# One line of first transfers, and the norm of a core's own tokens moved into the third tile

## The edit

SP's list is put in another order: the first columns of tiles 0 and 1 as before, then weight chunk 1 (which ACT issued before), the rest of tile 0, chunk 2, the rest of tile 1, chunks 3 to 7, tile 2, and only then gate weights, own tokens and constants. ACT, DVE, POOL and PE have their lists changed to fit. ACT and DVE go through all weight chunks before they touch gate weights or own tokens. The matmul that sums the own squares over partitions moves from tiles 0 and 1, behind chunk 4, to the middle of tile 2, and each history tile's sum of squares comes one place later, the last behind chunk 5 of tile 6. POOL makes the low part of tile 3 before that of the own tokens. The arithmetic is unchanged.

```diff
@@ -385,10 +385,10 @@
         OUT_BANK = (7, 2, 3, 4) * 2
         FIRST_MORE = {J_MORE: ((kv_done, HT + 1), (xh_sq, HT)), J_MORE + NMORE[0] + NMORE[1]: (at("outer_done"), (xh_ssq, HT))}
         WARM_UP = 14
-        OWN_NORM_AFTER = 5
         GATES_AFTER = 4
         SUMS_AFTER = 4
-        SUMS_IN = {2: (0,), 3: (1, 2), 4: (3,), 5: (4, 5), 6: (6,)}
+        SUMS_IN = {2: (), 3: (0, 1), 4: (2,), 5: (3, 4), 6: (5,)}
+        LAST_SUM_AFTER = 6
         OWN_BREAKS = (3, 5, 6)
         WV_POOL = (0, 1, 2)
         WV_BREAK = 4
@@ -444,18 +444,16 @@
             load_first(0)
             sp.dma_start(vecs[:], vecs_d).then_inc(vecs_in, 16)
             load_first(1)
+            load_chunk(1)
             load_hist(0)
+            load_chunk(2)
             load_hist(1)
-            load_chunk(2)
+            for j in range(3, J_Q):
+                load_chunk(j)
+            load_hist(2)
             sp.dma_start(wg_raw[:], w_g_d).then_inc(wg_in, 16)
-            load_chunk(3)
-            load_chunk(4)
             sp.dma_start(x_own[:], x_own_d).then_inc(x_own_in, 16)
-            load_chunk(5)
-            load_hist(2)
             sp.dma_start(consts[:], consts_d).then_inc(consts_in, 16)
-            load_chunk(6)
-            load_chunk(7)
             for j in range(3, HT):
                 load_hist(j)
             for j in range(J_Q, J_MORE):
@@ -507,14 +505,14 @@
                 pool.wait_ge(*at("first_hi", j + 1))
                 pool.tensor_tensor(xh_mov[j][:, 1, 0:K1], xh_raw[:, j, 0:K1], xh_mov[j][:, 0, 0:K1].bitcast(F32), ALU.subtract)\
                     .then_inc(ev["first_lo"], 1)
-            for j in range(3):
+            for j in range(4):
                 hist_lo(j)
             pool.wait_ge(vecs_in, 16)
             pool.tensor_copy(ubuf[:, :, 0:BUF], vec("buf").rearrange("p (g t) -> p g t", g=G)).then_inc(ev["ubuf_first"], 1)
             pool.wait_ge(*at("own_xn_hi"))
             pool.tensor_tensor(xn_mov[:, :, 1, :], own_f[:, :, C0:E], xn_mov[:, :, 0, :].bitcast(F32), ALU.subtract)\
                 .then_inc(ev["own_xn_lo"], 1)
-            for j in range(3, HT):
+            for j in range(4, HT):
                 hist_lo(j)
 
 
@@ -601,7 +599,6 @@
 
             act.dma_start(raw_chunk(0)[:, 0:W], w_kv_d[0, :, 0:W]).then_inc(half_in, 16)
             act.dma_start(raw_chunk(0)[:, W:KV], w_kv_d[0, :, W:KV]).then_inc(ring_in[0], 16)
-            act.dma_start(raw_chunk(1), w_kv_d[1]).then_inc(ring_in[1], 16)
             act.wait_ge(*at("ones_set"))
             act.activation(warm[:], eps[:], ACT.Sqrt).then_inc(ev["tables"], 1)
             first_hi(0)
@@ -612,47 +609,40 @@
             hi(1)
             hist_hi(0)
             hist_hi(1)
-            hi(2)
-
+            for j in range(2, J_Q):
+                hi(j)
+            hist_hi(2)
+            act.wait_ge(x_own_in, 16)
+            act.activation(sq_own, x_own[:], ACT.Square).then_inc(ev["own_sq"], 1)
             act.wait_ge(*at("wg_scaled"))
             act.wait_ge(*at("rows_zeroed"))
             act.activation(wg_row[:, :, 0:H], wg_f[:, :, 0:H], ACT.Copy).then_inc(ev["wg_hi"], 1)
             act.activation(wg_row[:, :, 32:32 + H], wg_f[:, :, H:2 * H], ACT.Copy).then_inc(ev["wg_hi"], 1)
-            hi(3)
-            hi(4)
-
-            act.wait_ge(x_own_in, 16)
-            act.activation(sq_own, x_own[:], ACT.Square).then_inc(ev["own_sq"], 1)
-            hi(5)
-            hist_hi(2)
-            hi(6)
-            act.wait_ge(*at("own_ssq_sum"))
-            act.wait_ge(*at("ones_set"))
-            act.activation(own_rstd[:], ps[:, 7, 0:E], ACT.Sqrt, bias=eps[:], scale=1.0 / D).then_inc(ev["own_std"], 1)
-            hi(7)
             hist_square(0)
-            act.wait_ge(*at("own_xn"))
-            act.activation(xn_mov[:, :, 0, :], own_f[:, :, C0:E], ACT.Copy).then_inc(ev["own_xn_hi"], 1)
             hist_keys(0)
             hist_keys(1)
             hist_hi(3)
+            act.wait_ge(*at("own_ssq_sum"))
+            act.activation(own_rstd[:], ps[:, 7, 0:E], ACT.Sqrt, bias=eps[:], scale=1.0 / D).then_inc(ev["own_std"], 1)
             hist_square(1)
+            act.wait_ge(*at("own_xn"))
+            act.activation(xn_mov[:, :, 0, :], own_f[:, :, C0:E], ACT.Copy).then_inc(ev["own_xn_hi"], 1)
             hist_square(2)
             hist_hi(4)
+            hist_keys(2)
             hist_square(3)
-            hist_keys(2)
             hist_hi(5)
+            hist_keys(3)
             hist_square(4)
-            hist_keys(3)
             hist_hi(6)
-            hist_square(5)
-            hist_square(6)
             hist_keys(4)
             act.wait_ge(*at("rows_out"))
             act.activation(gi[:, 0, :], own_rows[0:H], ACT.Identity, bias=rows("b_row", 0, H))
             act.activation(gf[:, 0, :], own_rows[32:32 + H], ACT.Identity, bias=rows("b_row", 32, H))
             act.activation(gi[:, 1, :], own_rows[64:64 + H], ACT.Copy)
             act.activation(gf[:, 1, :], own_rows[96:96 + H], ACT.Copy).then_inc(ev["gates_rows"], 1)
+            hist_square(5)
+            hist_square(6)
             hist_keys(5)
             act.wait_ge(xh_sum, HT)
             act.activation(hist_rstd[:, 0, :], ps[:, 7, SSQ_COL:SSQ_COL + HT], ACT.Sqrt, bias=eps[:], scale=1.0 / D)\
@@ -790,46 +780,53 @@
             dve.wait_ge(vecs_in, 16)
             lo(0)
             lo(1)
+            for j in range(2, J_Q):
+                lo(j)
             dve.wait_ge(wg_in, 16)
             dve.tensor_tensor(wg_f[:], wg_raw[:], along(vec("g_mix"), 2 * H), ALU.mult).then_inc(ev["wg_scaled"], 1)
-            lo(2)
-            lo(3)
-            lo(4)
+            dve.wait_ge(*at("own_sq"))
+            dve.tensor_reduce(own_rstd[:], sq_own.rearrange("p k t -> p t k"), AX.X, ALU.add).then_inc(ev["own_ssq"], 1)
+            hist_gates(0)
+            hist_values(0)
             dve.wait_ge(*at("wg_hi"))
             dve.tensor_tensor(wg_row[:, :, 64:64 + H], wg_f[:, :, 0:H], wg_row[:, :, 0:H].bitcast(F32), ALU.subtract)\
                .then_inc(ev["wg_lo"], 1)
             dve.tensor_tensor(wg_row[:, :, 96:96 + H], wg_f[:, :, H:2 * H], wg_row[:, :, 32:32 + H].bitcast(F32),
                               ALU.subtract).then_inc(ev["wg_lo"], 1)
-            dve.wait_ge(*at("own_sq"))
-            dve.tensor_reduce(own_rstd[:], sq_own.rearrange("p k t -> p t k"), AX.X, ALU.add).then_inc(ev["own_ssq"], 1)
-            lo(5)
-            lo(6)
-            lo(7)
+            hist_gates(1)
+            hist_values(1)
+            hist_sum(0)
             dve.wait_ge(*at("own_std"))
             dve.reciprocal(own_rstd[:], own_rstd[:]).then_inc(ev["own_rstd"], 1)
             dve.wait_ge(*at("own_rstd"))
             dve.tensor_tensor(own_f[:], x_own[:], across(own_rstd[:], KT), ALU.mult).then_inc(ev["own_xn"], 1)
-            hist_gates(0)
-            hist_values(0)
             dve.wait_ge(*at("own_xn"))
             dve.tensor_tensor(hn[:], own_f[:], along(vec("g_mix"), E), ALU.mult).then_inc(ev["own_hn"], 1)
-            hist_gates(1)
-            hist_values(1)
-            hist_sum(0)
             hist_sum(1)
+            hist_gates(2)
+            hist_values(2)
+            sample_product(0)
+            sample_product(1)
             hist_sum(2)
-            for k in range(2):
-                sample_product(k)
-            for j in range(3, HT):
-                if j == GATES_AFTER + 1:
-                    dve.wait_ge(*at("gates_done"))
-                    dve.tensor_reduce(own_rows[:], ps[0:96 + H, 7, 0:2 * N].rearrange("q (a t) -> q t a", a=2), AX.X, ALU.add)\
-                       .then_inc(ev["rows_out"], 1)
-                hist_sum(j)
-                hist_gates(j - 1)
-                hist_values(j - 1)
-                for k in range(2 * (j - 2), min(2 * (j - 1), KT)):
-                    sample_product(k)
+            sample_product(2)
+            hist_gates(3)
+            hist_values(3)
+            hist_sum(3)
+            sample_product(3)
+            sample_product(4)
+            dve.wait_ge(*at("gates_done"))
+            dve.tensor_reduce(own_rows[:], ps[0:96 + H, 7, 0:2 * N].rearrange("q (a t) -> q t a", a=2), AX.X, ALU.add)\
+               .then_inc(ev["rows_out"], 1)
+            hist_gates(4)
+            hist_values(4)
+            hist_sum(4)
+            sample_product(5)
+            sample_product(6)
+            hist_gates(5)
+            hist_values(5)
+            hist_sum(5)
+            sample_product(7)
+            hist_sum(6)
 
             f_own, i_own = gf[:, 0, CHUNK], gi[:, 0, CHUNK]
             dve.wait_ge(*at("gates_rows"))
@@ -1173,13 +1170,13 @@
             for _ in range(WARM_UP):
                 pe.matmul(ps[:, 7, 0:P], ones[:], ones[:], start=True, stop=True)
 
-            kv_tokens((0, 1), range(0, OWN_NORM_AFTER), end=False)
-            pe.wait_ge(*at("own_ssq"))
```

(15 more changed lines are left out.)

## What the kernel has to compute

```python
hn = rmsnorm(x, g_mix)                       # x * rsqrt(mean(x*x) + eps) * g_mix
proj = jnp.einsum('btd,dc->btc', hn, w_in)
q, k, v, o, gates, u = ...                   # columns of proj; k is scaled by dh ** -0.5
gates = gates + b_gate
h_cell, C1, n1, m1 = mlstm_chunkwise(q, k, v, gates[..., :H], gates[..., H:], C0, n0, m0, chunk)
h_m = head_rmsnorm(h_cell, g_head) * o
p = ...                                      # causal window means of u, a linear map per group
x = x + jnp.concatenate([h_m, p], -1) @ w_out
h2 = rmsnorm(x, g_ffn)
x = x + (silu(h2 @ w_gate) * (h2 @ w_up)) @ w_down
y = rmsnorm(x, g_final)
```

## Baseline

| | before |
|---|---|
| time, median of 3 runs | 288.47 us (288.15 to 289.36) |
| the profiled execution: its own time | 288.69 us |
| the profiled execution: span of its slowest core | 286.8 us |
| spans of the eight cores | 285.3 to 286.8 us |
| granted TensorE clock of the eight cores, means | 0.985 to 0.997 |
| PE busy | 274.1 us (96%) |
| DVE, ACT, POOL busy | 109.9, 64.3, 38.5 us |
| tiles 0 and 1 on PE end, tile 2 begins | 35.56 us after the start |
| PE waits between 0 and 90 us | 2.9, 1.4 (at the start), 0.7, 0.4 us |

### Its profile

The page is one execution under the profiler, slowest core; times in us unless marked ns, Lnnn a source line. Parts: engine busy times, 40 slices in busy tenths (PEclk is TensorE's granted clock), DMA queues, the critical chain, the costliest instruction groups (busy, mean ns, idle before and its releaser), DMA issues.

```text
span 286.8 us, 5638 instructions; the slowest of 8 cores (285.3 to 286.8 us)
## 1 busy us (share of the span) xinstructions
PE 274.1 (96%) x2137; PEld 262.2 (91%) x2137; DVE 109.9 (38%) x227; ACT 64.3 (22%) x127; POOL 38.5 (13%) x42
## 2 busy tenths in 40 slices
PE   7599999999999999999999999999999999999990
PEld 7579999999999879999999999999999999999980
DVE  1286788695620347152842042222222222000003
ACT  4376436131203110000314240000000002101010
POOL 2153234330000015103212100000000000000000
PEclk9899999999999999999999999999999999999996
DMA  5995215545400007999999999999999999910001
GB/s 141 313 325 194 73 23 162 185 149 146 134 14 0 0 2 184 235 348 325 346 337 334 125 117 262 327 317 356 340 338 316 292 350 337 331 49 2 0 0 74
DMA packets 18098, 56.68 MB, mean 198 GB/s; under 512 B 3348, under 2 KB 3608, under 8 KB 18072
## 3 DMA queue, kind: packets, MB, share of 16 engines
q1 hardware_dynamic: 17488, 54.75, 62.5%
q10 hardware_dynamic: 584, 1.59, 2.6%
HBM read 55.20 MB, written 1.12 MB: 196 GB/s over the span
## 4 chain that ended last, share of the span: by engine, by line
PE 91%; DMA 4%; DVE 2%; SPq 1%; issue 0%; DVEq 0%; ACT 0%; ACTq 0%
PE ps L1084 35%; PE ps L1163 30%; PE ps L1367 14%; PE ps L1310 5%; DMA wg_raw<-w_g 4%; PE ps L1241 2%; DVE kv_lo L737 1%; PE ps L1197 0%; PE ps L1093 0%; PE ps L1170 0%; DVE rstd L1071 0%; PE ps L1299 0%; PE ps L1260 0%; PE ps L1268 0%; PE ps L1248 0%
## 5 line engine op out<-in xcount | busy, mean ns | idle before, releaser
L1163 PE MATMUL ps<-kv_hi,xh_mov 128*128 128x512 f32 x336 | 63.5, 325 | 3.3 <-ACT xh_mov L588 2.9
L1163 PEld LDWEIGHTS ps<-kv_hi,xh_mov 128*128 128x128 f32 x336 | 52.4, 191 | 8.8 <-issue 3.8
L1084 PE MATMUL ps<-xn,more 128*128 128x129 f32 x446 | 50.6, 274 | 0.0
L1084 PEld LDWEIGHTS ps<-xn,more 128*128 128x128 f32 x446 | 50.2, 191 | 0.0
L1163 PE MATMUL ps<-kv_lo,xh_mov 128*128 128x512 f32 x168 | 36.3, 326 | 0.7 <-DVE kv_lo L737 0.7
L1163 PEld LDWEIGHTS ps<-kv_lo,xh_mov 128*128 128x128 f32 x168 | 28.4, 193 | 3.4 <-issue 0.8
L1084 PE MATMUL ps<-xn,ring 128*128 128x129 f32 x256 | 28.9, 274 | 0.0
L1084 PEld LDWEIGHTS ps<-xn,ring 128*128 128x128 f32 x256 | 28.7, 191 | 0.0
L1367 PE MATMUL ps<-hid,more 128*128 128x129 f32 x236 | 26.7, 274 | 0.0
L1367 PEld LDWEIGHTS ps<-hid,more 128*128 128x128 f32 x236 | 26.5, 191 | 0.0
L1060 DVE TENSOR_TENSOR gu<-ps,rstd 128x258 f32<-128x258 f32 x22 | 9.4, 426 | 43.7 <-PE ps L1084 43.5
(11 more groups left out here) (225 smaller groups left out, 256.9 us busy)
## 6 DMA issues: line engine op xcount, KB each, us to landing
more<-w_gu SPq DMA_DIRECT2D x28, 512.0 KB, 18.5
ring<-w_gu SPq DMA_DIRECT2D x16, 512.0 KB, 18.9
more<-w_down SPq DMA_DIRECT2D x11, 512.0 KB, 18.0
ring<-w_quo SPq DMA_DIRECT2D x8, 512.0 KB, 5.1
more<-w_out SPq DMA_DIRECT2D x8, 512.0 KB, 15.1
ring<-w_kv SPq DMA_DIRECT2D x6, 516.0 KB, 13.4
xh_raw<-x_hist SPq DMA_DIRECT2D x5, 512.0 KB, 3.5
ring<-w_down SPq DMA_DIRECT2D x5, 512.0 KB, 18.8
```

The lines of the kernel that those rows point to most:

```text
L1084: ins = pe.matmul(out, w[:, i, :], mov(k), start=begin and i == 0, stop=end and i == len(ks) - 1)
L1163: ins = pe.matmul(out, tokens(j, x, k), c(w[:, k]), start=first and head, stop=last and w is kv_lo)
```

## On the chip

The kernel now needs 0.51% more time.

The change made the kernel slower: 290.13 us median against 288.40, a ratio of 1.0051 with a 95% interval of 1.0039 to 1.0062. The forecast was 286.7 us. In two of the 20 executions with the change (315.9 and 334.74 us) cores of one die ran at a lower clock; they are in the median and not in the ratio, and the other 18 have a median of 289.97 us.

A forecast was written before the change was run, and what follows sets the result against it. PE, hardly waiting from about 19 us on, was taken as the bound, so savings before tile 2 reach the end. Terms summed to 1.1 to 3, likeliest 1.8 us, off 288.47: 286.7 us, range 285.0 to 288.4.

The forecast's parts named there:

- every microsecond ahead of tile 2 reaches the end: PE hardly waits from about 19 us on, so a microsecond saved before tile 2 begins (35.56 us) should reach the end.
- tile 1 starts 1.6 to 2.2 us earlier: PE's 2.9 us wait for tile 1's first columns shrinks, as chunk 1's 516 KB (1.6 us) leave ACT's queue.
- the 0.7 us behind the gate weights goes: PE's 0.7 us wait for chunk 2's low part vanishes once DVE handles the gate weights behind all chunks.
- what the late rest of tile 1 takes back: Tile 1's rest lands 1.6 us later, ahead of chunk 2's high part on ACT; PE waits 1 us or more.
- a net gain of 1.1 us: Net at PE's chunk 2, beginning near 16.8 instead of 17.5 us, counting low-part waits of 0.7 us old, 0.3 new.
- The likeliest gain of 1.8 us: Whole-kernel saving: likeliest value in a sum of 1.1 to 3 us, the upper end if early bytes come quicker.
- most of the stretch at the low clock stays where it is: Behind the wait for tile 1's first columns, most of PE's 4.9 us at clock 0.66 and 0.64 should stay.
- the moved norm and sums are harmless: Last sum of squares comes 2.8 us later; ACT's steps behind it end at 94.6, before tile 6's keys at 95.0.
- The way to a slower kernel that the forecast named: Single line feeds chunk 1 and tile 1 later than two queues; PE waits 2 us more, clock stays low longer: 289.5 us.

## Looking back

### Why the prediction was wrong

**The main cause.** The forecast was 1.8 us less than before; the measured ratio is 1.0051, about 1.5 us more. The change sends the rest of tile 1 behind weight chunk 2, while ACT's list still takes it ahead of chunk 2's high part. So ACT stands idle until it lands (2.79 us on core 6, up to 15.83 us) although chunk 2 lands first: with ACT's two steps swapped it took chunk 2 at 13.9 us as a mean of the eight cores, against 15.3 with the change. PE waits behind ACT (1.5 to 2.5 us on the eight cores), and on five of them the clock granted to it falls behind that wait. That exchange alone, put into the old kernel, cost 0.59% (290.21 us). With it taken out of the changed kernel the time was 287.55 us, and with the transfers left as changed but ACT's two steps swapped the kernel took 287.53 us. Both are 0.3% faster than before the change and, by the ratios to before (0.997 against 1.0051), 0.8% faster than with it.

**Right: every microsecond ahead of tile 2 reaches the end.** PE hardly waits behind it (once, 0.7 us, in both kernels on core 6). Core 6 was 1.97 us later in the middle of tile 2, and its last step on DVE began 2.14 us later (284.07 against 281.93 us). On all eight cores, those that gained too, that last step moved by what the middle of tile 2 had moved and 0.15 to 0.17 us more. The forecast's path was right; what it sent down that path had the wrong sign.

**Right on core 6, but worth nothing there: tile 1 starts 1.6 to 2.2 us earlier.** It started 1.64 us earlier (9.07 against 10.71 us); ACT had its first columns 1.0 to 1.8 us earlier on six cores and no earlier on cores 3 and 4. On core 6 chunks 0 and 1 were done at 15.4 instead of 17.5 us, and all of it went into the new wait of 2.43 us. A gain ahead of a wait that ends by a transfer is not a gain.

**Wrong: the 0.7 us behind the gate weights goes.** The wait stayed (0.84 us). The step read that DVE stood for the gate weights and then worked on them before chunk 2's low part. But that low part also needs chunk 2's high part, which ended at 14.95 + 1.16 = 16.11 us, and it began at 16.22 us: the gate weights held its start back by 0.1 us at most. What made it late was its length, 2.90 us where it takes 1.29 with POOL idle. Core 6 before (16.22 to 19.12 us for the first of the three on DVE):

```profile
14.00 4.02 POOL L503 TENSOR_TENSOR xh_mov<-xh_raw,xh_mov 128x768 fp32r<-128x768 f32 x2 [2.56 <-ACT xh_mov L584]
...
16.22 5.30 DVE L737 SCALAR_TENSOR_TENSOR kv_lo<-ring,vecs_sb,kv_hi 128x1032 fp32r<-128x1032 f32 x3
```

and with the change, chunk 1 with POOL idle:

```profile
11.86 1.29 DVE L727 SCALAR_TENSOR_TENSOR kv_lo<-ring,vecs_sb,kv_hi 128x1032 fp32r<-128x1032 f32 x1 [2.90 <-ACT kv_hi L575]
```

Before, POOL was at work until 18.02 us and DVE ended at 19.1; after, POOL until 18.65 and DVE at 19.75. Both end 1.1 us behind POOL. Whether DVE would have got ahead of POOL's second step, which began at 16.2 us, without the gate weights is not shown. The Trainium skill, "SBUF — State Buffer", section "SBUF: two separate sides", says that a VectorE instruction with two inputs in SBUF and a GpSimd instruction that reads SBUF each take one shared pair of ports for the whole instruction, and that the later one is blocked until the other is done. By that rule the low part is over about its own length after POOL; the trace agrees to 0.2 us. With ACT's steps swapped DVE came first and took 1.29 us.

**Wrong: what the late rest of tile 1 takes back was mis-sized.** The forecast had chunk 2 begin at 16.8 us on PE. By its own terms it should have said 13.8 us, when ACT took tile 1's rest before, + 1.6 for chunk 2's bytes ahead of it + 0.75 for ACT's step + 1.15 for chunk 2's high part = 17.3. It was 17.86 us, as the rest of tile 1 was taken at 15.83, not 15.4. So the two kernels' chunk 2 begin 0.36 us apart the other way, and its low part 0.62 us later, where a net gain of 1.1 us was forecast. The likeliest gain of 1.8 us stood above that net on the chance that the early bytes come quicker; on core 6 tile 1's rest came later than reckoned, not earlier.

**Wrong: most of the stretch at the low clock stays where it is.** The forecast gave the clock behind the new wait no price. The place of the low clock is what changed its price. Before, it lay on chunks 0 and 1 (10.7 to 15.6 us on core 6), and the work behind it had to wait for data in any case. With the change it follows the wait ahead of chunk 2, on five of eight cores, with nothing behind it to absorb it: core 6 took 23.5 us instead of 21.9 for the same work. With five matmuls of no use put into the wait, and the late landing still in it, the kernel took 288.62 us, 1.0013 of before instead of 1.0051, so against before the clock is the greater part of what the change cost (1.1 us, 0.5 to 1.7 with the intervals). Against the changed kernel with tile 1's rest ahead (0.9971), the late landing at full clock costs 0.0042 and the clock 0.0038, about half each.

**Wrong: one core was taken for all.** The forecast reckoned on core 6. In the middle of tile 2 three cores were 0.3 to 0.9 us earlier and the others 0.3 to 1.97 us later, and the time is that of the latest. The mean of the cores moved by 0.44 us there, the latest by 1.9.

**Right: the moved norm and sums are harmless in this order of transfers.** No wait of PE for them is in the trace after, and with them in place and tile 1's rest ahead of chunk 2 the kernel took 287.55 us; they were not put back by themselves. That holds only with the chunks early: with the old order of transfers and the new lists the kernel took 291.15 us, since the copy that frees PE's banks then stood behind the own steps and PE waited 1.1 to 2.5 us for it.

The way to a slower kernel that the forecast named (a single line of transfers feeds chunk 1 and tile 1 later, and PE waits there) is not what happened: PE's wait for tile 1's first columns fell from 2.9 to 0.4 us on core 6. With chunk 1 on a second queue again the kernel took 289.13 us (ratio 1.0034, its interval overlapping that of the change), and tile 1's rest came at 14.8 us against 14.6 as a mean.

### What to carry to other kernels

When transfers are reordered, each engine's list has to be read beside the new order of landings: an engine that goes through a fixed list holds back what has landed while it waits for what has not. Work saved ahead of a transfer-bound wait only lengthens that wait, and on PE a longer wait can cost again in the clock behind it, so price an idle gap with what follows it. And where the metric is the slowest of several cores, look at the wait on every core, since a gain on three of eight is no gain.

### What the runs showed of the hardware

- The granted clock fell after waits that were not long. With the change, cores 2, 3, 5 and 6 waited 2.0 to 2.5 us ahead of chunk 2, then 0.2 to 0.8 us for its low part, and all four fell behind it; cores 0 and 4 waited 1.5 and 1.6 us and kept 1.00; of cores 1 and 7, with 1.9 us, one fell. The length of the wait does not decide it alone. With tile 1's rest sent ahead of chunk 2, core 4 waited 2.12 us at 8.5 us and 1.71 ahead of chunk 2 and kept 1.00; with that exchange alone in the old kernel, core 3 fell behind waits of 0.94 and 0.84 us and core 5 kept 1.00 behind 1.69 and 0.84. Values between the two levels of 2.4 and 1.2 GHz, such as 0.89, are means over a stretch. It differs from execution to execution: a core's mean clock was 0.985 or less in 21 of 144 cases with the change, and in 16 of 224 of the kernel before, run beside four of the experiments; with five matmuls of no use in the wait it was in none of 96.
- A VectorE operation with two inputs in SBUF (128x1032) took 1.29 us alone and 2.90 us beside GpSimd. In these cases the later one was lengthened: with ACT's two steps swapped VectorE took 1.29 us and GpSimd's step, begun 0.8 us behind it, 2.19 us instead of 1.83. A small one, the scaling of the gate weights, took 0.87 us beside GpSimd and 0.22 without.
- Moving chunk 1 to ACT's queue changed when tile 1's first columns came (9.46 instead of 8.51 us on core 6, 8.9 instead of 8.2 as a mean) and not when tile 1's rest came. The Trainium skill, "DMA: Bandwidth & Descriptors", section "Queues, rings and completion order", says that each DMA engine takes turns between the queues that have work. By that rule a second queue takes turns from the first while the DMA engines are busy; the trace agrees in that tile 1's rest came no earlier (14.8 against 14.6 us as a mean).
